# An encoder trunk in fp32: two plain and nine seven-product groups in each feed-forward, with half down products between the last three

### What does this kernel compute?

```python
def swiglu(h, w_gate, w_up, w_down):
    return (jax.nn.silu(h @ w_gate) * (h @ w_up)) @ w_down
...
    for l in range(DEPTH):
        x = x + 0.5 * swiglu(rmsnorm(x, norm_ffn1[l]), ffn1_gate[l], ffn1_up[l], ffn1_down[l])
        h = rmsnorm(x, norm_mix[l])
        z = h @ w_in[l]
...
        x = x + merged @ w_out[l]
        x = x + 0.5 * swiglu(rmsnorm(x, norm_ffn2[l]), ffn2_gate[l], ffn2_up[l], ffn2_down[l])
    return x
```

### What was edited?

Each feed-forward has two plain and nine seven-product groups. Both plain groups share one joint down product in the front. Three pairs stay in the loop; the last three groups are written out behind it.

The diff is cut to what matters here. First the constants:

```diff
-PLAIN = 3
+PLAIN = 2
 FAST = GROUPS - PLAIN
-PAIRS = FAST // 2
-DOWNS = 2 + PAIRS
+PAIRS = FAST // 2 - 1
+ADDS = 8 * (2 + PAIRS) + 4
 PIECE, RING, PROD = 1024, 6, 7
...
+OP_ORDER = (S1, S3, N2, A11, S4, A12, A22)
 PRODUCTS = ((0, A11), (1, S1), (3, S3), (2, N2), (0, A12), (3, A22), (1, S4))
+ADDED = 4
 
```

In a seven-product group, the products 5 to 7 are added in PSUM onto what the banks PB0, PB3 and PB1 already hold from earlier products. The sums c11 and v_sum and the copy c5 are gone; c22 and the sigmoid read PSUM directly. Product 7 waits for c22. DVE's `sums` and what reads them:

```diff
+                def sums(F, tile):
+                    done(T0 + tile + 3)
+                    dve.wait_ge(c1_copied, F + 1)
+                    dve.tensor_tensor(u2, c1, PB[2][:, :], ALU.add).then_inc(u2_done, 1)
+                    dve.wait_ge(u2_done, F + 1 + FREE)
+                    dve.tensor_tensor(u3, u2, PB[3][:, :], ALU.add).then_inc(u3_done, 1)
+                    dve.wait_ge(u3_done, F + 1)
+                    dve.tensor_tensor(c22, u3, PB[1][:, :], ALU.add).then_inc(c22_done, 1)
+
+                def gate_hi(F, tile):
+                    done(T0 + tile + 5)
+                    dve.wait_ge(c22_done, F + 1)
+                    dve.tensor_tensor(c21, u2, PB[3][:, :], ALU.add).then_inc(c21_done, 1)
+
+                def silu_low(F):
+                    dve.wait_ge(sig_lo_ready, F + 1)
+                    dve.tensor_tensor(silu_lo, PB[0][:, :], silu_lo, ALU.mult).then_inc(silu_lo_ready, 1)
+
...
+                def last_three():
+                    i = PAIRS
+                    B, I = PAIR_TILE + TILES_PAIR * i, PAIR_ITEM + ITEMS_PAIR * i
+                    F, q = FAST * F4 + 2 * i, g0 + PLAIN + 2 * i
+
+                    def third(j):
+                        lo(I + THIRD + j, LAST_SLOTS[THIRD + j], PIECE, piece_src[j])
+
+                    for j in (2, 3, 4, 5, 6):
+                        piece_lo(i, 0, j)
+                    chain(i, 0)
+                    sums(F + 1, B + PROD)
+                    down_half_lo(I + 2 * PROD, LAST_SLOTS[2 * PROD], raw[:, 2, :], 0)
+                    down_half_lo(I + 2 * PROD + 1, LAST_SLOTS[2 * PROD + 1], down_second, 0)
+                    gate_hi(F + 1, B + PROD)
+                    silu_low(F + 1)
+                    third(0)
+                    hidden_hi(F + 1, q + 1)
+                    up_lo(F + 1, B + PROD)
+                    hidden_lo(F + 1)
+                    third(1)
+                    y_low(q + 1, 1, 0)
+                    y_low(q + 1, 1, 1)
+                    t2(F + 2)
+                    third(2)
+                    add_down(1 + i, B + 2 * PROD, 0, AB)
+                    third(3)
+                    t4(F + 2, q + 2)
+                    for m in (1, 2):
+                        add_down(1 + i, B + 2 * PROD, m, AB)
+                    third(4)
+                    add_down(1 + i, B + 2 * PROD, 3, AB)
+                    third(5)
+                    third(6)
+                    down_half_lo(I + FINAL, LAST_SLOTS[FINAL], raw[:, 2, :], 1)
+                    sums(F + 2, B + 2 * PROD + 4)
+                    down_half_lo(I + FINAL + 1, LAST_SLOTS[FINAL + 1], down_second, 1)
+                    silu_low(F + 2)
+                    gate_hi(F + 2, B + 2 * PROD + 4)
+                    hidden_hi(F + 2, q + 2)
+                    up_lo(F + 2, B + 2 * PROD + 4)
+                    hidden_lo(F + 2)
+                    down_half_lo(I + FINAL + 2, LAST_SLOTS[FINAL + 2], raw[:, 1, :], 0)
+                    y_low(q + 2, 2, 0)
+                    y_low(q + 2, 2, 1)
+                    down_half_lo(I + FINAL + 3, LAST_SLOTS[FINAL + 3], raw[:, 1, :], 1)
                     if f == 0:
                         split(unit(l, 0))
                     elif l < DEPTH - 1:
                         first_split(l + 1, 0)
                     for m in range(KT):
-                        add_down(e, D, m, PAIR_BANKS)
+                        add_final(B + 3 * PROD + 4, m, LAST_DOWN_BANKS)
                         if norm_after is not None and m:
                             gained_lo(norm_after, m - 1)
                     if norm_after is not None:
```

The last part of this shows DVE's list for the last three groups: the half down products (columns 0 to 511 of the output, tiles 0 to 3) of the first two stand between the second and the third group; the other halves of them and the third group's down follow at the end. PE's list for the same:

```diff
+                def group(F, item, slots, bank3_free, bank2_free):
+                    free = ((silu_lo_ready, F + FREE), (c12_done, F + FREE), bank3_free, bank2_free,
+                            (c1_copied, F + 1), (u3_done, F + 1), (c22_done, F + 1))
+                    for j, (bank, op) in enumerate(PRODUCTS):
+                        pe.wait_ge(*free[j])
+                        product(item + j, slots[j], PB[bank], op, j >= ADDED)
...
+                def last_three():
+                    I, F, added = PAIR_ITEM + ITEMS_PAIR * PAIRS, FAST * F4 + 2 * PAIRS, ADDS * F4 + 8 * (1 + PAIRS)
+                    slots, q, banks = LAST_SLOTS, g0 + PLAIN + 2 * PAIRS, LAST_DOWN_BANKS
+                    group(F, I, slots[:PROD], (ffn_x, added + 6), (ffn_x, added + 5))
+                    group(F + 1, I + PROD, slots[PROD:2 * PROD], (c21_done, F + 1 + FREE), (u2_done, F + 1 + FREE))
+
+                    split_done(I + 2 * PROD)
+                    pe.wait_ge(hid_lo, 2 * q + 2)
+                    pe.wait_ge(ffn_x, added + 8)
+                    for m in range(4):
+                        down_half(slots[2 * PROD], 0, m, AB[m], True, False)
+                    split_done(I + 2 * PROD + 1)
+                    pe.wait_ge(hid_lo, 2 * q + 4)
+                    for m in range(4):
+                        down_half(slots[2 * PROD + 1], 1, m, AB[m], False, True).then_inc(tiles_done, 1)
+
+                    group(F + 2, I + THIRD, slots[THIRD:FINAL], (c21_done, F + 2 + FREE), (u2_done, F + 2 + FREE))
+
+                    split_done(I + FINAL)
+                    for m in range(4, KT):
+                        pe.wait_ge(ffn_x, added + 8 + m - 4 + 1)
+                        down_half(slots[FINAL], 0, m, banks[m], True, False)
+                    split_done(I + FINAL + 1)
+                    for m in range(4, KT):
+                        down_half(slots[FINAL + 1], 1, m, banks[m], False, False)
+                    split_done(I + FINAL + 2)
+                    pe.wait_ge(hid_lo, 2 * q + 6)
+                    for m, free in enumerate((silu_lo_ready, c12_done, u2_done, c21_done)):
+                        pe.wait_ge(free, F + 3 + FREE)
+                        down_half(slots[FINAL + 2], 2, m, banks[m], True, True).then_inc(tiles_done, 1)
+                    split_done(I + FINAL + 3)
+                    for m in range(4, KT):
+                        down_half(slots[FINAL + 3], 2, m, banks[m], False, True).then_inc(tiles_done, 1)
 
                 gate(0, 0, 0, True)
...
                 up(0, 1, 0)
                 up(0, 1, 1)
-                split_done(4)
-                pe.wait_ge(hid_lo, 2 * g0 + 2)
-                for m in range(KT):
-                    bank_free(0, m)
-                    down_part(2, 1, m, AB[m % 4], True, True).then_inc(tiles_done, 1)
-                gate(5, 4, 2)
-                split_done(6)
-                up(0, 2, 0)
-                up(0, 2, 1)
-                down_two(7, 1, 1, 2)
+                down_two(4)
                 pe.wait_ge(op_lo_ready, 7 * F4 + 7)
-                pe.wait_ge(ffn_x, 8 * (DOWNS * F4 + 2) + 6)
                 with pe.Fori(0, PAIRS) as i:
                     pair(i)
```

POOL's subtractions for the first seven-product group of a feed-forward wait for the low part of the fourth weight of the front instead of for those of all plain groups; in the first feed-forward they are put among POOL's transfers:

```diff
+            def edges(l, f, n):
+
+                F4 = 2 * l + f
+                q = GROUPS * F4 + PLAIN + n
+                pool.wait_ge(ffn_landed[0][0], 16 * (q + 1))
+                pool.wait_ge(ffn_landed[1][0], 16 * (q + 1))
+                if n:
+                    before = PAIR_ITEM + (ITEMS_PAIR * ((n - 1) // 2) + PROD * ((n - 1) % 2) if n < FAST - 1
+                                          else ITEMS_PAIR * PAIRS + PROD)
+                    pool.wait_ge(weights_lo, ffn_item(l, f) + LO_CREDIT + before + 2)
+                    pool.wait_ge(t_ready, 2 * (FAST * F4 + n - 1) + 1)
+                elif F4:
+                    pool.wait_ge(weights_lo, ffn_item(l, f) + LO_CREDIT + 4)
+                pool.tensor_tensor(t1_sum, b12, b11, ALU.subtract).then_inc(edge_ready, 1)
+                pool.wait_ge(edge_ready, 2 * (FAST * F4 + n) + 1)
+                pool.wait_ge(ffn_landed[1][1], 16 * (q + 1))
+                pool.tensor_tensor(b12, b22, b12, ALU.subtract).then_inc(edge_ready, 1)
 
             def weight_edges(l, f):
-
-                F4, I0 = 2 * l + f, ffn_item(l, f) + LO_CREDIT + PAIR_ITEM
-
...
-                    pool.wait_ge(weights_lo, I0)
                 for n in range(FAST):
-                    edges(n, I0 + ITEMS_PAIR * ((n - 1) // 2) + PROD * ((n - 1) % 2))
-
+                    edges(l, f, n)
+
+            decays(0, 7)
+            edges(0, 0, 0)
+            decays(7, DEPTH * RET_HEADS)
+            nearest(0, 2)
+            edges(0, 0, 1)
+            nearest(2, DIL_HPG)
+            for n in range(2, FAST):
+                edges(0, 0, n)
             for l in range(DEPTH):
```

SP's loads for the third plain group are gone, a second semaphore tells the two down places apart, and the first loads of a later feed-forward wait for other items:

```diff
                 if l or f:
-                    after(-3 if f == 0 else -2)
+                    after(-5 if f == 0 else -2)
                     whole(0, 0)
-                    after(-3 if f == 0 else -1)
+                    after(-1)
```

### What does the profiler show before the change?

One profiled execution on the slowest core, in us unless ns is written; L12 is line 12 of the kernel. 1 busy time (PEld: TensorE's weight loads), 2 busy tenths in 40 slices (PEclk: granted clock), 3 DMA queues, 4 the chain that ended last, 5 costly groups with the idle time before them and its releaser, 6 DMA issues.

```text
span 2632.8 us, 38540 instructions
## 1 busy us (share of the span) xinstructions
PE 2619.0 (99%) x14658; PEld 2306.5 (88%) x14658; DVE 1881.9 (71%) x2462; ACT 1097.5 (42%) x1561; POOL 239.9 (9%) x143
## 2 busy tenths in 40 slices
PE   8999999999999999999999999999999999999999
PEld 6899998888888888999988999888888888889998
DVE  8788865564665467888878888664755644689887
ACT  5343444454543233443433434444544522333333
POOL 2512100000000000211001111000000000001110
PEclk9999999999999999999999999999999999999999
DMA  7433233233224333333223332432322333324331
GB/s 239 124 104 96 80 128 101 81 93 95 83 66 144 100 106 99 111 113 104 88 81 112 96 104 71 153 92 64 115 82 80 100 116 98 115 80 137 96 96 56
DMA packets 293325, 269.70 MB, mean 102 GB/s; under 512 B 14036, under 2 KB 272513, under 8 KB 292685
## 3 DMA queue, kind: packets, MB, share of 16 engines
q1 hardware_dynamic: 288072, 259.09, 31.8%
q0 software_dynamic: 4512, 5.04, 0.7%
q10 hardware_dynamic: 646, 4.31, 0.4%
HBM read 259.75 MB, written 13.28 MB: 104 GB/s over the span
## 4 chain that ended last, share of the span: by engine, by line
PE 89%; DVE 5%; issue 2%; ACT 2%; DMA 1%; POOL 0%; SPq 0%; DVEq 0%; ACTq 0%; POOLq 0%
PE proj L574 22%; PE proj L576 22%; PE proj L575 22%; PE acc L574 6%; PE acc L575 6%; PE acc L576 6%; DVE ring_lo L1566 1%; ACT ring_hi L1111 1%; PE acc L844 1%; DVE xs L1592 1%; DVE work L1733 1%; DMA raw<-in_ffn_down 1%; PE acc L783 0%; DVE y_lo L1596 0%; DVE work L1580 0%
## 5 line engine op out<-in xcount | busy, mean ns | idle before, releaser
L574 PE MATMUL proj<-h_hi,ring_hi 128*128 128x512 f32 (+1 forms) x1664 | 572.1, 344 | 0.9 <-DVE work L1620 0.8
L576 PE MATMUL proj<-h_hi,ring_lo 128*128 128x512 f32 (+1 forms) x1664 | 567.2, 341 | 0.0
L575 PE MATMUL proj<-h_lo,ring_hi 128*128 128x512 f32 (+1 forms) x1664 | 566.8, 341 | 0.0
L574 PE MATMUL proj<-y_hi,ring_hi 128*128 128x256 f32 (+1 forms) x1376 | 427.1, 310 | 0.0
L576 PE MATMUL proj<-y_hi,ring_lo 128*128 128x256 f32 (+1 forms) x1376 | 426.8, 310 | 0.0
L575 PE MATMUL proj<-y_lo,ring_hi 128*128 128x256 f32 (+1 forms) x1376 | 426.7, 310 | 0.0
L574 PEld LDWEIGHTS proj<-h_hi,ring_hi 128*128 128x128 f32 x1664 | 316.1, 190 | 37.2 <-issue 1.7
L1111 ACT ACTIVATE ring_hi<-raw 128x1024 fp32r<-128x1024 f32 (+1 forms) x175 | 223.9, 1281 | 299.1 <-PE acc L576 210.5
L576 PEld LDWEIGHTS proj<-h_hi,ring_lo 128*128 128x128 f32 x1664 | 315.8, 190 | 35.7
L575 PEld LDWEIGHTS proj<-h_lo,ring_hi 128*128 128x128 f32 x1664 | 316.2, 190 | 33.7
L1566 DVE TENSOR_TENSOR ring_lo<-raw,ring_hi 128x1024 fp32r<-128x1024 f32 (+1 forms) x176 | 296.6, 1688 | 48.7 <-ACT ring_hi L1111 48.2
(11 more groups left out here) (276 smaller groups left out, 3876.3 us busy)
## 6 DMA issues: line engine op xcount, KB each, us to landing
raw<-in_ffn_gate SPq DMA_DIRECT2D x88, 512.0 KB, 3.9
raw<-in_ffn_up SPq DMA_DIRECT2D x88, 512.0 KB, 4.2
raw<-in_w_in SPq DMA_DIRECT2D x136, 256.0 KB, 3.6
raw<-in_w_in SPq DMA_DIRECT2D x60, 512.0 KB, 4.7
raw<-in_ffn_down SPq DMA_DIRECT2D x56, 512.0 KB, 4.4
work<-in_ffn_down SPq DMA_DIRECT2D x32, 512.0 KB, 6.1
raw<-in_w_out SPq DMA_DIRECT2D x16, 512.0 KB, 4.1
raw<-in_w_ret_o SPq DMA_DIRECT2D x12, 512.0 KB, 3.8
```

Of the source, the lines that this page charges most:

```text
L574: pe.matmul(o, s_hi, m_hi, start=start, stop=False)
L575: pe.matmul(o, s_hi, m_lo, start=False, stop=False)
L576: return pe.matmul(o, s_lo, m_hi, start=False, stop=stop)
```

### What were the times without the change?

| what | value |
|---|---|
| median of three runs | 2634.12 us (2633.31 to 2634.90) |
| the profiled execution, its own time | 2634.64 us |
| its span | 2632.8 us |
| PE busy | 2619.0 us (99%) |
| DVE busy | 1881.9 us (71%) |
| ACT busy | 1097.5 us (42%) |
| POOL busy | 239.9 us (9%) |

### Did it help?

New time over old: 1.0037, so close to no change.

The median of the changed kernel is **2643.23 us** (2641.79 to 2648.81), against 2634.02 us of the kernel before beside it: a ratio of 1.0037, with an interval of 1.0027 to 1.0047. So it is slower by 9.2 us. The profiled execution took 2643.88 us with a span of 2642.1, 9.3 more than the span before.

A forecast was written before the change was run, and what follows sets the result against it. PE was taken as the bound, busy 99% of the span (DVE 71%). −6.4 − 3.0 + 6.8 + 0.5 + 5.2 = +3.1 us on the median 2634.12 gave 2637 us (chance 0.45, own range 2634 to 2641); whole range 2629 to 2645.

The forecast's parts named there:

- rival (3): Last three groups: POOL's subtraction delays the second y_lo, 5 to 7 us in four feed-forwards, 2643 us; chance 0.23.
- what PE saves: Gate and up of one group per feed-forward go from 21.76 to 20.17 us; four save 6.4 us.
- waits that go: PE's waits for y_lo and DVE's work in fronts and first pairs' openings vanish, with their restarts: −3.0 us.
- plain front, u3: Piece 2's low comes 1.7 us later, so PE waits for u3 at four first-pair openings: +6.8 us (0 to 9.2).
- three adds and copies fewer: Each seven-product group loses two DVE adds and one ACT copy, off PE's path: 0 us.
- last three groups, y_lo: Second group's half down products need y_lo with 0.5 us of slack: +0.5 us (0 to 0.8).
- feed-forward to heads, twice: DVE's split of the heads' weights comes later, so PE waits 2.6 us for h_lo each time: +5.2 us (0 to 7).
- own signs: Altogether wrong if PE's busy time doesn't fall, or if PE waits inside the pair loop.
- The first sign: PE's busy time was to fall by about 6 us; otherwise the prediction is altogether wrong.
- the won case: First-pair openings where POOL wins against DVE's lows: u3 wait of 1.1 us, against 2.3 where it loses.
- Rivals (1): Plain front: POOL's subtractions fall into DVE's waits, the 6.8 us stays out, u3 waits under 0.5: 2630 us; chance 0.17.
- (2): Plain front and way to the heads: both covers hold, no wait for u3 or h_lo: 2625 us; chance 0.15.

The follow-up runs named there:

- e9: Kernel before with only products 4 to 6 added up in PSUM, two DVE adds and one ACT copy fewer per seven-product group: 2633.41 us.
- e5: Changed kernel; in the first group of every pair the last two down adds of the joint product before stand behind u2, u3 and c22: 2640.25 us.
- e6: Changed kernel; in the first feed-forward POOL issues one decay and four bias transfers behind its subtractions for each of the first eight seven-product groups: 2636.66 us.
- e10: Changed kernel; before the heads SP waits for all low parts but the last three, not all, ahead of the rope tables: 2637.07 us.
- e11: Changed kernel with the edits of e5, e6 and e10 together: 2626.14 us, ratio 0.997 to the kernel before.
- e1: Changed kernel; in the first feed-forward POOL's decay table transfers wait until the second plain group's down weights have landed: 2645.82 us.
- e3: Changed kernel; in every pair the last two down adds of the joint product before stand behind piece 2's low part: 2657.17 us.
- e8: Changed kernel; for each feed-forward's first seven-product group POOL only clears the first sum and subtracts 16 of 1024 columns for the second: 2640.24 us.

### Why was the prediction right or wrong?

The range held the time, 2643.2 in 2629 to 2645, and the sign was named, at 0.35; the likeliest case, 2637 with its own range to 2641, was missed by 6. The time is that of rival (3), but not its mechanism: that the range held it is luck. Its upper end was there for a wait for y_lo that did not come, and what filled it was a load that the prediction had at no price; without that the terms of the sum, as measured, give about 2635.

The measured column compares stretches of PE from start to start with undisturbed ones: 40.31 us for a pair, 21.76 for a joint down product in the front. Its rows add up to 9.4, and the span grew by 9.3.

| step of the prediction | forecast | measured |
|---|---|---|
| what PE saves | −6.4 | −6.4 (20.15 us a group) |
| waits that go | −3.0 | −3.6 |
| plain front, u3 | +6.8 (0 to 9.2) | +4.8 |
| three adds and copies fewer | 0 | 0 (e9: −0.5, interval around 0) |
| last three groups, y_lo | +0.5 | 0 |
| feed-forward to heads, twice | +5.2 (0 to 7) | +5.9 |
| second down load of the first feed-forward | none | +8.3 |
| PE's first products, and the first lone down product | none | +0.4 |

- **What PE saves** and **the waits that go** hold. Each restart cost 0.24 to 0.29 us beyond its wait, not 0.16. By its own signs the prediction would be wrong altogether: PE's busy time did not fall, and one wait for u3, 0.70 us, stands in the second group of the first pair of the first feed-forward (125.70; gone in e5 and e6). The first sign was badly chosen, since slow matmuls count as busy and hid the saving: 2.5 us are those behind the long wait, and 3.6 more go in e10 (2615.9), where the heads' tiles come in time. In e11 it shows, with 7.4 us less.
- **The plain front** holds in its mechanism and is mis-sized in one choice. Piece 2's low was to end 4.9 us after the first product begins; it ended 4.79 after (the first product at 1050.31, in the rows below). The low was held to 4.42 us by POOL, as said. But I let POOL lose against DVE in two of four openings, and it won in all four (2.76 to 2.94 us, near the winning 2.95 of the earlier trace rows). So three openings waited 0.92, 1.2 with the restart, near the 1.1 for the won case, and none 2.3; the first feed-forward's opening did not wait, because its joint down product was itself late (in e6, where it isn't, it waits 1.47). Timeline after, of DVE, POOL and PE:

```profile
1053.88 1.22 DVE L1665 TENSOR_TENSOR ring_lo<-raw,ring_hi 128x1024 fp32r<-128x1024 f32 x1
...
1059.14 2.76 POOL L556 TENSOR_TENSOR cos_sin<-raw 128x1024 f32<-128x1024 f32 x1 [33.60 <-DMA raw<-in_ffn_up]
...
1064.96 0.69 DVE L1719 TENSOR_TENSOR work<-work,proj 128x512 f32<-128x512 f32 x1
...
1065.78 0.38 PE L594 MATMUL proj<-h_hi,ring_hi 128*128 128x256 f32 x1 [0.92 <-DVE work L1719]
```

  The same waits were 1.65 to 1.69 in e1's profile and 0.91 to 0.93 in e6's, so this term has its own spread of about 2 us over three openings.
- **Adds and copies:** 0, by e9. DVE is not the bound in the pairs. e3 adds the warning that its slack at one step there (L1730) is 1.1 to 1.8 us, and in the first pairs only 0.2 to 0.6.
- **The last three groups** and **rival (3):** in the second feed-forward y_lo ended 4.74 us after its group's products, where 5.44 were to be had; POOL's second subtraction ran at 1273.87 and was done before the lows that matter. No wait for y_lo is in the list.
- **PE's first products:** after, PE's matmuls start 0.43 us apart up to 17.42 and 0.23 apart from 17.74 on; before, the change from the one to the other lies between 14.88 and 15.15. The granted clock reads 1.00 in both stretches. The first joint down begins at 59.95 after, where the first down product before began at 59.23 and lasted 0.3 too long. It begins between 58.95 and 59.95 in the profiles of the change and its variants, so a part of this 0.4 is chance; its cause stays open.
- **Feed-forward to heads** holds step by step: the split ends 18.8 us after the products (18.4 forecast), the last h_lo 29.4 (29.1). It shows not as one wait but as nine, each of 0.3 or less, because the tiles come 0.57 us too slowly one after the other: 3.1 and 2.8 in place of 2.6 each. **Rivals (1)** and **(2)** are out: u3's waits are above the 0.5 that (1) allows. e10 makes (2) true for the heads, and e11 for both places, 2626.14 where the rival had 2625.
- **The step that failed** is a sentence in the plain front: the second down low "end[s] at about 1024.8; PE needs that low after six half tiles of 1.36, at 1025.95, so no wait here". It was worked out on the second feed-forward's clock and taken for all four, and in three of them it is right. It looked at DVE's list alone. In the first feed-forward the low waits not for DVE's list but for its load, which lands 14.3 us after it is issued, beside POOL's decay tables. The trace of before had the number, 12.3 us for those loads in 50 to 72 us; the prediction gives this load no time at all, and for the up load it takes the page's median over all 88, 4.2. e6 takes the step's cause away and the 8.3 us go with it, down to 21.76 us for the joint product. And the price of a long wait is more than the wait: 5.6 of idle brought 2.5 of half clock, a term that the prediction has for no case.

### What carries over to other kernels?

When a change takes work out of a stage that runs several times, lay the new order on each of its instances, the first above all, with the transfers that happen to run there: a slow load that was hidden by 27.8 us of other work shows up only when the cover is gone, and a median over all loads does not show it. An engine's full list is not cured by moving a step past work that had filled a wait (e3), and a burst of transfers not by moving it back as a whole (e1): what nobody waits for goes behind the step that PE waits for (e5), and transfers in pieces that are spread over many groups (e6). And a gain that the sum says is there can be had even when the time got worse: each wait that took its place was named by a row, and removing three of them turned +9.2 into −7.8 us.

### What did the runs show of the hardware that I had not expected?

- After 5.6 us without work PE ran at a granted clock of 0.51 for 5.23 us (12 matmuls of 512 columns), and after 4.02 us of idle in e1 at 0.67 on average over 5.18 us. The nine waits of 0.3 us at the heads left no such mark.
- Loads of 512 KB on SP's queue took 12.3 (before) and 12.0 us (after), in the median of two, beside POOL's decay tables of 448 KB each, and 3.9 with one such table under way (e6).
- POOL's subtraction of 16 columns took 2.01 us beside a DVE low of 2.29 (e8), and 0.22 in the first feed-forward of e8, with no DVE operation beside it: nearly all of the 2.01 is waiting.
